# Samples moved to the end of layer two, a weight load moved behind the first spreading, and another order of blocks behind the samples

## The edit

GpSimd issues the load of ga's first weights only once the first unit's `Sb` has been filled, ahead of the second unit's rows and the projection's weights. In the unit behind the samples, v stands ahead of the convolution and u ahead of the statistics, on TensorE, ScalarE and VectorE and in the ring of banks. In layer two the samples' unit is the last one, so this other order is used once, in layer one. The rest of the diff finds the layer-one unit of a tile by its tile, since the layers now differ in order.

```diff
-            if t == (n_seq // 2) * tiles_per_seq:
+            if t == ((n_seq // 2) * tiles_per_seq if l == 0 else n_tiles):
                 units.append(Unit(len(units), l, n_tiles, False, True, True, 1, NS, n_tiles * TT,
...
+    of_tile = {un.tile: un for un in units[:LU]}
...
                 if n:
                     pe_out(e, units[n - 1])
-                    pe_conv(e, un)
-                    pe_v(e, un)
-                    pe_stats(e, un)
-                    pe_in_block(e, un, "u")
+                    if units[n - 1].sample:
+                        pe_v(e, un)
+                        pe_conv(e, un)
+                        pe_in_block(e, un, "u")
+                        pe_stats(e, un)
+                    else:
+                        pe_conv(e, un)
+                        pe_v(e, un)
+                        pe_stats(e, un)
+                        pe_in_block(e, un, "u")
                     pe_in_block(e, un, "ga")
...
-                act_conv(e, un)
-                act_v(e, un)
-                act_mean(e, un)
-                act_u(e, un)
-                act_vn(e, un)
+                if units[n - 1].sample:
+                    act_v(e, un)
+                    act_conv(e, un)
+                    act_u(e, un)
+                    act_vn(e, un)
+                    act_mean(e, un)
+                else:
+                    act_conv(e, un)
+                    act_v(e, un)
+                    act_mean(e, un)
+                    act_u(e, un)
+                    act_vn(e, un)
                 act_ga(e, un)
...
-                if n:
+                if n and units[n - 1].sample:
+                    dve_out(e, units[n - 1])
+                    dve_vbn(e, un)
+                    dve_vshift(e, un)
+                    dve_csum(e, un)
+                    dve_rstd(e, un)
+                elif n:
                     dve_out(e, units[n - 1], un)
                     dve_vbn(e, un)
                     dve_rstd(e, un)
...
-            pool_weight(e, 0, "ga")
             e.wait_ge(s_mh, 1)
             for un in units:
                 n = un.n
                 if n == 0:
                     e.wait_ge(s_sb, SB[1])
+                    pool_weight(e, 0, "ga")
                 if n + 1 < LU:
                     pool_xT(e, n + 1)
...
-            un, src = units[n], units[n - LU]
+            un, src = units[n], of_tile[units[n].tile]
```

More of the change, by code:

```diff
@@ L150, in build_nc @@
             ring_out(units[n - 1])
+        v_first = n == 0 or units[n - 1].sample
+        if v_first:
+            for j in range(un.nj):
+                pb.add((n, "v", j), "A")
+        if n:
             for m in range(4):
                 pb.add((n, "conv", m), "A")
-        for j in range(un.nj):
-            pb.add((n, "v", j), "A")
-        if n:
+        if not v_first:
+            for j in range(un.nj):
+                pb.add((n, "v", j), "A")
+        if n and not v_first:
             pb.add((n, "mean", 0), "A")
@@ L159, in build_nc @@
             pb.add((n, "u", m), "A")
+        if n and v_first:
+            pb.add((n, "mean", 0), "A")
+            pb.add((n, "sq", 0), "D")
         if n == 0:
@@ L936, in pool_program @@
                     e.wait_ge(s_ev["D"], pb.empty((n, "bv", 3)))
-                    e.tensor_scalar(out=alast[:, :, 0:1, :], in0=alast[:, :, 0:1, :], scalar1=0.5, scalar2=None,
+                    ns = len(un.segs)
+                    e.tensor_scalar(out=alast[:, :, 0:ns, :], in0=alast[:, :, 0:ns, :], scalar1=0.5, scalar2=None,
                                     op0=ALU.mult).then_inc(s_al, 1)
@@ L1023, in sp_xload @@
                 else:
-                    e.wait_ge(s_xst[j], 16 * CH[j][n - LU + 1])
+                    e.wait_ge(s_xst[j], 16 * CH[j][of_tile[un.tile].n + 1])
                     src = x1f[r:r + PT, :]
```

## The computation

```python
h = jnp.einsum('bsd,de->bse', x, w_in)
u, v, ga, bv, bg, gb = jnp.split(
    h, [W_A, 2 * W_A, 3 * W_A, 3 * W_A + W_B, 3 * W_A + 2 * W_B], axis=-1)
u = jax.nn.gelu(u, approximate=False)
v = layer_norm(jax.nn.gelu(v, approximate=False), a_ln_g, a_ln_b)
y_a = u * spatial_gating(v, a_ws, a_bias) * jax.nn.silu(ga)
a = bv * jax.nn.sigmoid(bg)
c, new_hist = depthwise_causal_conv(conv_hist, a, b_conv_w, b_conv_b)
y_b = jax.nn.silu(layer_norm(c, b_ln_g, b_ln_b)) * jax.nn.silu(gb)
y = jnp.einsum('bse,ed->bsd', jnp.concatenate([y_a, y_b], axis=-1), w_out)
x_new = layer_norm(ALPHA * x + y, post_ln_g, post_ln_b)
```

## The kernel as it stood

| | us |
|---|---|
| median of 3 runs | 2213.77 |
| lowest run | 2213.07 |
| the profiled execution | 2212.16 |
| its span on the slowest core | 2210.6 |
| TensorE busy in the span | 2098.7 |
| VectorE busy | 1510.6 |
| ScalarE busy | 1017.1 |
| GpSimd busy | 910.7 |
| TensorE waiting for `Sb` (5 times) | 36.4 |

### Profiler output for the unedited kernel

One profiled execution on the slowest core, in us unless ns is written; L12 is line 12 of the kernel. 1 busy time (PEld: TensorE's weight loads), 2 busy tenths in 40 slices (PEclk: granted clock), 3 DMA queues, 4 the chain that ended last, 5 costly groups with the idle time before them and its releaser, 6 DMA issues.

```text
span 2210.6 us, 42499 instructions; the slowest of 8 cores (2200.9 to 2210.6 us)
## 1 busy us (share of the span) xinstructions
PE 2098.7 (95%) x14052; PEld 965.5 (44%) x14052; DVE 1510.6 (68%) x2371; ACT 1017.1 (46%) x1871; POOL 910.7 (41%) x1271
## 2 busy tenths in 40 slices
PE   6599999999889999999999999999989999999994
PEld 2244444444444444444444444444444444444442
DVE  2476666786667666778666677766675667787666
ACT  1344445554445444445534455544453444555442
POOL 1235444553523454445334334434440443444344
PEclk9799999999999999999999999999999999999997
DMA  9865465455636655655988443544236344435431
GB/s 150 176 155 128 120 136 136 124 134 140 126 80 155 155 114 127 139 126 143 191 168 184 117 123 106 131 117 132 77 112 122 99 116 120 121 110 136 117 95 62
DMA packets 209447, 283.07 MB, mean 128 GB/s; under 512 B 94224, under 2 KB 162192, under 8 KB 205392
## 3 DMA queue, kind: packets, MB, share of 16 engines
q1 hardware_dynamic: 191920, 229.24, 40.1%
q0 software_dynamic: 17312, 51.12, 14.2%
HBM read 140.20 MB, written 85.54 MB: 102 GB/s over the span
## 4 chain that ended last, share of the span: by engine, by line
PE 88%; SPq 4%; DMA 3%; DVE 2%; issue 1%; POOL 1%; ACT 0%; DVEq 0%; POOLq 0%; ACTq 0%
PE pb L329 47%; PE pb L420 18%; PE pb L362 11%; PE pb L341 10%; SPq L991 3%; DMA w_gb<-wb 1%; DMA Sb<-a2T 1%; PE pb L404 1%; SPq L981 1%; PE pb L371 1%; DVE xres L646 0%; DVE yT L640 0%; DVE xres L660 0%; POOL yT L892 0%; POOL psc L852 0%
## 5 line engine op out<-in xcount | busy, mean ns | idle before, releaser
L420 PE MATMUL pb<-w_o,yT 128*128 128x512 bf16 x2080 | 461.5, 383 | 15.8 <-POOL yT L892 11.8
L660 DVE SCALAR_TENSOR_TENSOR xres<-xres,pb 128x512 f32<-128x512 f32 (+1 forms) x260 | 173.2, 684 | 354.1 <-PE pb L420 354.1
L476 ACT ACTIVATE nt_a<-xres 128x512 bf16<-128x512 f32 (+1 forms) x260 | 162.7, 626 | 366.2 <-DVE xres L660 365.9
L420 PEld LDWEIGHTS pb<-w_o,yT 128*128 128x128 bf16 x2080 | 205.2, 99 | 266.1 <-issue 26.1
L885 POOL TENSOR_TENSOR tT<-tT,tmpa 128x512 f32<-128x512 f32 x128 | 182.0, 1450 | 321.8 <-ACT tmpa L559 321.7
L850 POOL TENSOR_TENSOR psc<-pst 128x2 f32<-128x2 f32 x130 | 85.3, 657 | 537.7 <-ACT nt_a L476 537.5
L362 PE MATMUL pb<-Sb,Wst 128*32 128x512 bf16 (+1 forms) x4352 | 239.2, 379 | 36.4 <-DMA Sb<-a2T 36.4
L329 PE MATMUL pb<-xT,w_bg 128*128 128x512 bf16 (+1 forms) x1088 | 234.5, 375 | 19.7 <-DMA w_bg<-wb 19.7
L497 ACT ACTIVATE sgb<-pb 128x512 f32<-128x512 f32 x128 | 76.4, 597 | 362.6 <-PE pb L329 362.6
L329 PE MATMUL pb<-xT,w_bv 128*128 128x512 bf16 (+1 forms) x1088 | 230.8, 370 | 8.8 <-DVE csq L770 7.6
L329 PE MATMUL pb<-xT,w_ga 128*128 128x512 bf16 (+1 forms) x1088 | 228.8, 368 | 3.6 <-ACT vn L537 3.6
(11 more groups left out here) (102 smaller groups left out, 2573.1 us busy)
## 6 DMA issues: line engine op xcount, KB each, us to landing
Sb<-a2T SPq DMA_DIRECT2D x512, 135.0 KB, 3.8
xres<-xp SPq DMA_DIRECT2D x64, 512.0 KB, 7.9
x1f<-xres SPq DMA_DIRECT2D x64, 512.0 KB, 2.8
xres<-x1f SPq DMA_DIRECT2D x64, 512.0 KB, 6.4
yp<-xres SPq DMA_DIRECT2D x64, 512.0 KB, 2.7
x1b<-xres POOLq DMA_DIRECT2D x64, 256.0 KB, 4.8
xT<-xpT POOLq DMA_DIRECT2D x15, 1024.0 KB, 10.1
w_o<-wb POOLq DMA_DIRECT2D x4, 1024.0 KB, 22.1
```

The lines of the kernel that those rows point to most:

```text
L420: ins = e.matmul(bank(key)[:un.pt, :], lhsT=yT[:, k, 128 * j:128 * j + un.pt], rhs=W["o0" if n2 == 0 else "o1"][:, k, :], start=(k == 0), ...
L476: e.activation(out=junk[:PT, n2, :], in_=xres[j][:PT, 512 * n2:512 * n2 + 512], func=AF.Square, accum_out=pst[:PT, j, 1, n2:n2 + 1]).then_ ...
L660: e.scalar_tensor_tensor(out=xres[j][:PT, 512 * n2:512 * n2 + 512], in0=xres[j][:PT, 512 * n2:512 * n2 + 512], scalar=ALPHA, in1=bank(key) ...
```

## A guess before measuring

TensorE was taken to bound the kernel, busy 2098.7 of 2210.6 us. Taking off 5 us at the start, 8 behind the samples of layer one and 12 at the end, 25 in sum, gave 2189 us, range 2179 to 2202.

## Measured

Run time went down by 0.92%.

| | before | after |
|---|---|---|
| median, us | 2215.28 (4 runs) | 2193.2 (4 runs, 2192.32 to 2194.54) |
| ratio, 95% interval | | 0.9908 [0.9892, 0.9923] |
| the profiled execution, us | 2212.16 | 2193.51 |
| its span on the slowest core, us | 2210.6 | 2192.0 |
| mean span of the eight cores, us | 2206.9 | 2186.7 |

The kernel is about 1% faster: 22.1 us by the medians of the table, 21.2 by the means of 2214.5 (three executions of the kernel before) and 2193.3 (four of the changed one).

The account below looks back on a forecast made before the run.

Parts of the forecast that it names:

- The end, forecast as 12 us: End of the kernel: with layer two's samples last, the kernel ends near 2199 where 2210.6 stood, 12 us off.
- The samples' price in the middle (34.9 us): Layer two: the samples lengthen 1619.69 to 1718.57 to 98.9 us, 34.9 over a plain tile.
- 12 us to the last gate: End of the kernel: about 12 us from the samples' statistics, at 2166.7, to their last gate.
- The start, forecast as 5 us: First convolution: without ga's 1 MB of weights the spreading copies land near 69 instead of 75; 5 us off.
- Behind the samples of layer one, forecast as 8 us: Layer one: v (7 us) fills the convolution's wait of about 7 us, and its 9.38 us run shortens; 8 us off.
- I count 1 us against it: Behind layer one's samples: the vector chain has one block less ahead of it, counted as a 1 us cost.
- the sum, 25 us forecast: Whole kernel: start 5 us, layer one 8 us and end 12 us off, so 2189 us.
- The way in which it could have become slower: Start and end: ga's weights land 20 us after the spreading, samples' tail 15 us longer; near 2216 us; slower 0.02.

## Afterwards

### Why the prediction was right in its sum, and wrong in one term

**The main cause: the kernel now ends with 64 rows instead of 512.** With the samples moved to the end of layer two alone, the kernel took 2197.9 us where the kernel before took 2212.1 beside it: 14.2 us less, where the whole change took off 21.2 (2214.5 to 2193.3). As mean spans of the eight cores it is 14.7 of 20.2 us. TensorE's timelines show from what. The end of the kernel before, on its slowest core:

```profile
2165.01 1.08 PE L404 MATMUL pb<-WmT,vn 128*64 128x128 bf16 x32
2177.86 16.53 PE L420 MATMUL pb<-w_o,yT 128*128 128x512 bf16 x64 [11.77 <-POOL yT L892]
```

Before, from the end of the last tile's gating matmuls (2166.1) to the end of the span (2210.6) there were 44.5 us: 11.8 of waiting for the gates, 16.5 of projection, 16.2 of normalising and storing. After, from the samples' first matmul at that place (bg, 2126.7) to the end (2192.0) there are 65.3 us. In the kernel before, the samples cost 34.9 us more than a plain tile in the middle of the layer, so 30.4 are left: 11.6 in place of the waiting, 6.2 of projection (16 matmuls instead of 64), 12.6 to the end (one group of rows instead of four). 10.3 + 3.6 + 0.2 make 14.1. The wait itself was not saved: the last tile's wait is filled by the samples' blocks, but the samples have one of their own of 10.1 us, which nothing stands behind to fill.

**The end, forecast as 12 us, was 14.** The samples' price in the middle (34.9 us) and their statistics (35.6 forecast, 35.9 measured) were right. The chain behind them was put a little too long: 12 us to the last gate was 10.6, 7 of projection 6.2, 13.6 of normalising and storing 12.6. (By its own terms the forecast ends at 2199.3, 11.3 us below 2210.6, and was rounded to 12.) As a mean of the cores the end gave 14.3 us.

**The start, forecast as 5 us, was 4.** The reasoning was that ga's weights compete with the 16 spreading copies, that these would land 6 us sooner, and that ga's load would end as the convolution does. The first convolution started 5.7 us sooner as a mean of the cores (67.5 against 73.3), and the second unit's gb 4.0 (109.6 against 113.6). ga's weights landed 10.0 us after their issue as a mean of the cores, as forecast, but 11.3 on the slowest core, 2.7 us later than TensorE wanted them there; on three of the eight cores it waited for them. With the load put back alone in front of the copies, the kernel took 2197.2 us, 3.9 more, and the convolution started at 73.2 again. The Trainium skill, "DMA: Bandwidth & Descriptors", section "Queues, rings and completion order", says that each DMA engine serves the queues that have work for it in turn, a packet at a time. The traces are in line with it, though none shows the turns themselves: taking 1 MB off GpSimd's queue shortened the time in which SyncE's queue issued its 16 copies from 25.0 to 18.3 us as a mean of the cores, and with the load put back it was 25.2.

**Behind the samples of layer one, forecast as 8 us, came 0.9.** The forecast was that v fills the convolution's wait of 7 us, and that VectorE's chain of norms, with one block less ahead of it, costs little: "I count 1 us against it". This is the term that failed. That v fills the wait for `Sb` was right: the convolution no longer waited 7.0 us and took 7.1 instead of 9.4. But u in front of the statistics gave nearly all of it back: the next unit's bv waited 6.3 us and took 1.5 us more, its first 3.3 us at a granted clock of 0.52. bv writes to the banks that the gating matmuls fill, and these are read by VectorE only after its whole chain of norms. That chain starts at the statistics. Behind them TensorE had ga, the gating and bg to do, about 15 us; the chain took 21. The engines on the slowest core, from the statistics on:

```profile
627.79 0.59 PE L381 MATMUL pb<-csq,onesb 128*128 128x512 bf16 x2
...
628.54 2.92 ACT L559 ACTIVATE vn<-tmpa,sm 128x512 bf16<-128x512 f32 x4
631.36 0.57 ACT L535 COPY mean_sb<-pb 128x512 f32<-128x512 f32 x1
...
632.60 0.69 DVE L744 SCALAR_TENSOR_TENSOR nt_a<-pb,nt_a 128x512 f32<-128x512 f32 x1 [8.82 <-ACT nt_a L536]
...
634.47 6.38 POOL L914 TENSOR_TENSOR tT<-tT,tmpa 128x512 f32<-128x512 f32 x4 [15.32 <-ACT tmpa L575]
634.80 1.58 DVE L758 TENSOR_TENSOR csq<-rstd_b 128x512 f32<-128x512 f32 x1
...
641.50 0.69 DVE L760 TENSOR_TENSOR csq<-csq 128x512 f32<-128x512 f32 x1
...
648.70 2.72 DVE L793 SCALAR_TENSOR_TENSOR csq<-pb,cvec,Bt 128x512 f32<-128x512 f32 x4
```

VectorE waits 4.2 us from the statistics' end (628.4) to its first step, 2.8 of them because ScalarE normalises v first; its reciprocal root takes 10.5 us, of which 3.5 are four steps stretched from 0.69 to 1.58 us while GpSimd multiplies; subtracting and scaling takes 5.6; then the first gate is released. In the forecast only the block that had moved was counted, not the ends of the chain on the three other engines. Three runs show it. With the old order put back behind the samples, the stage from the samples' bg to the second gb behind them was as long (112.4 us as a mean of the cores, against 112.6) and so was the kernel (2193.2 against 2193.3), so not even the 0.9 us is shown to be the new order's. With v in front but the statistics ahead of u on TensorE and ScalarE, bv did not wait, the stage took 107.5 us and the kernel 2185.1: v in front was worth 4.9 us, and u ahead of the statistics cost 5.1. With the mean alone moved ahead on ScalarE the wait at bv fell from 6.3 to 3.5 us.

So the sum, 25 us forecast and 21 to 22 measured, came near because a term 7 us too large was partly met by an end 2 us better; the mean spans of the profiled executions give 20.2. That is luck and a wide range, and says nothing for the term that failed. The way in which it could have become slower (ga's weights 20 us late, the samples' tail 15 us longer) did not come about: 11.3 us on the slowest core, and a tail shorter than added up.

### What to carry to other kernels

Try the unit with the fewest rows last: here its blocks filled the wait of the unit ahead, and what could not be overlapped, the last projection and store, was 14 us shorter. When blocks are reordered to fill a wait, find the longest chain that starts at each moved block and compare it with the work that is left on the bounding engine behind that block; a wait that is filled at one place can come back at the next bank. Compare stages as means over the cores when the cores of one execution differ by more than the effect.

### What the runs showed of the hardware

In the changed kernel VectorE's f32 steps with two operands on 128x512 took 0.69 us alone and 1.57 to 1.58 us while GpSimd multiplied f32 tiles of that size (four in 6.38 us, 1.6 each): about one VectorE step for each of GpSimd's. With the mean moved ahead on ScalarE, four later steps of the same chain took 1.57 to 1.58 us; with the statistics ahead of u, the reciprocal root was done before GpSimd multiplied, and its steps took 0.69 us each. The Trainium skill, "SBUF — State Buffer", section "Who interferes with whom", says that a VectorE instruction with two SBUF inputs contends with a GpSimd instruction that reads SBUF; the trace agrees.

The start differs from core to core by more than the change gains there: the second unit's bv started at 97.7 to 104.6 us on the cores of the changed kernel, and at 102.0 to 107.6 on those of the kernel before. Cores 1, 2, 5 and 6 were the later ones before and the earlier ones after, but which cores are early is no mark of the change: with the old order put back behind the samples, and the start as in the changed kernel, cores 0, 2, 5 and 6 were. No run here shows why.
